# A two-layer streaming encoder: the first layer's program block ends without the GpSimd DMA drain

### What is the reference?

```python
def reference(...):
    ...
    for layer in range(DEPTH):
        if layer % 2 == 0:
            yp, pp, kp, vp = even_mixer(rmsnorm(xp, norm_pre[layer]), *wts)
            ys, ps, ks_, vs = even_mixer(rmsnorm(xs, norm_pre[layer]), *wts, ...)
        else:
            yp, cp, np_, mp = odd_mixer(rmsnorm(xp, norm_pre[layer]), *wts)
            ys, cs_, ns, ms = odd_mixer(rmsnorm(xs, norm_pre[layer]), *wts, state=...)
        xp = xp + rmsnorm(yp, norm_post[layer])
        xs = xs + rmsnorm(ys, norm_post[layer])

def odd_mixer(h, w_in, b_gate, gain, w_out, state=None):
    proj = h @ w_in
    q, k, v, o, z, gates = jnp.split(proj, [W, 2 * W, 3 * W, 4 * W, 5 * W], axis=-1)
    ...
    out = (hn * jax.nn.sigmoid(o) * jax.nn.silu(z)).astype(h.dtype)
    return out @ w_out, C, n, m
```

### What was edited?

The block of layer 0 is opened with an option by which its end contains no drain of GpSimd's DMA queue. The block's end still brings all five engines together, and all semaphore waits of the programs stay as they were.

```diff
-            with nc.Block() as block:
+            with nc.Block(no_gpsimd_drain=True) as block:
                 block.tensor(pe0)
                 block.scalar(act0)
                 block.vector(dve0)
```

### What did one profiled run look like?

One profiled execution on the slowest core, in us unless ns is written; L12 is line 12 of the kernel. 1 busy time (PEld: TensorE's weight loads), 2 busy tenths in 40 slices (PEclk: granted clock), 3 DMA queues, 4 the chain that ended last, 5 costly groups with the idle time before them and its releaser, 6 DMA issues.

```text
span 1750.6 us, 31468 instructions; the slowest of 8 cores (1738.9 to 1750.6 us)
## 1 busy us (share of the span) xinstructions
PE 1525.0 (87%) x9737; PEld 776.2 (44%) x9737; DVE 998.7 (57%) x2202; ACT 864.1 (49%) x1450; POOL 265.4 (15%) x500
## 2 busy tenths in 40 slices
PE   4599999999999977408899999999999999999984
PEld 2244444444444444204355454554545545454442
DVE  1056565666655555304367575775857758577573
ACT  3255656455565444115366454564555645555341
POOL 2021221303121123100011010110101101011010
PEclk9799999999999988759899999999999999999996
DMA  9811322222132218962111111111111111110111
GB/s 179 154 37 51 108 81 77 83 87 97 49 109 85 76 62 175 192 113 87 37 56 61 49 74 49 61 61 49 74 48 62 61 49 73 49 49 37 37 61 61
DMA packets 54995, 133.92 MB, mean 76 GB/s; under 512 B 11821, under 2 KB 23237, under 8 KB 54578
## 3 DMA queue, kind: packets, MB, share of 16 engines
q1 hardware_dynamic: 36194, 109.75, 17.9%
q0 software_dynamic: 18640, 22.17, 8.7%
HBM read 115.86 MB, written 38.21 MB: 88 GB/s over the span
## 4 chain that ended last, share of the span: by engine, by line
PE 48%; DVE 3%; issue 2%; ACT 1%; POOL 1%; DMA 0%; DVEq 0%; SPq 0%; ACTq 0%; POOLq 0%
PE pD L1586 39%; PE pD L1561 2%; PE pR L1637 2%; PE pS L1612 1%; PE pR L1642 1%; PE pS L1650 1%; PE pS L1626 1%; PE pU L1650 1%; DVE AC L1838 1%; DVE tz L1902 0%; DVE AC L1850 0%; DVE gmx L1852 0%; DVE AC L1862 0%; DMA C_p<-hc 0%; POOL ln L2033 0%
## 5 line engine op out<-in xcount | busy, mean ns | idle before, releaser
L1586 PE MATMUL pD<-WA,hT 128*128 128x512 bf16 (+1 forms) x1584 | 380.5, 381 | 1.1 <-DVE hT L1807 0.8
L773 PE MATMUL pD<-hT,WA 128*128 128x512 bf16 x1024 | 240.2, 384 | 9.8 <-DMA WA<-w0in 9.3
L1586 PEld LDWEIGHTS pD<-WA,hT 128*128 128x128 bf16 (+1 forms) x1584 | 151.6, 98 | 159.7 <-issue 9.0
L1003 ACT ACTIVATE ex<-pS 128x1024 bf16<-128x1024 f32 (+3 forms) x156 | 154.6, 991 | 55.2 <-PE pS L828 53.1
L1220 DVE TENSOR_TENSOR ex<-ex,WB 128x512 bf16<-128x512 bf16 (+2 forms) x156 | 78.3, 502 | 178.2 <-ACT ex L1003 177.5
L1586 PE MATMUL pD<-hT,WB 128*128 128x512 bf16 (+1 forms) x576 | 142.7, 402 | 29.2 <-DVE tz L1902 29.0
L773 PEld LDWEIGHTS pD<-hT,WA 128*128 128x128 bf16 x1024 | 95.7, 99 | 131.0 <-issue 28.0
L781 PE MATMUL pD<-WA,hT 128*128 128x512 bf16 x544 | 132.1, 388 | 19.4 <-DMA WA<-w0in 17.4
L788 PE MATMUL pD<-W0out,mixedT 128*128 128x512 bf16 (+1 forms) x528 | 133.0, 402 | 17.1 <-DVE mixedT L1228 15.8
L1586 PE MATMUL pD<-WB,outT 128*128 128x512 bf16 (+1 forms) x528 | 130.6, 389 | 2.3 <-DVE outT L1807 2.2
L1586 PE MATMUL pD<-WB,hT 128*128 128x512 bf16 (+1 forms) x528 | 124.6, 379 | 0.0
(11 more groups left out here) (217 smaller groups left out, 2469.3 us busy)
## 6 DMA issues: line engine op xcount, KB each, us to landing
xr<-x1d SPq DMA_DIRECT2D x32, 512.0 KB, 3.3
xq<-x1d SPq DMA_DIRECT2D x32, 512.0 KB, 4.2
yp<-xq SPq DMA_DIRECT2D x32, 512.0 KB, 2.9
xr<-xp SPq DMA_DIRECT2D x30, 512.0 KB, 4.0
xq<-xp SPq DMA_DIRECT2D x28, 512.0 KB, 4.6
x1d<-xq SPq DMA_DIRECT2D x28, 512.0 KB, 2.9
WA<-w0in POOLq DMA_DIRECT2D x6, 1024.0 KB, 49.6
WA<-w1in POOLq DMA_DIRECT2D x3, 2048.0 KB, 50.4
```

What stands on the lines that cost most here:

```text
L773: i = e.matmul(out=out, lhsT=W0[:, kc, co:co + 128], rhs=rhs[:, kc, :], start=kc == 0, stop=kc == 7)
L1003: e.activation(out=ex[:, b, :, c0:512], in_=pS[:, :, c0:512], func=AF.Exp, scale=0.125).then_inc(*S["a_exp"].tick(s[1:]))
L1586: i = e.matmul(out=out, lhsT=lhs, rhs=rhs, start=kc == 0, stop=kc == 7)
```

### What were the times without the change?

| | before |
|---|---|
| median of 3 runs | 1748.18 us (1745.09 to 1899.62) |
| profiled execution, own time | 1753.04 us |
| its span, slowest core (1) | 1750.6 us |
| spans of the 8 cores | 1738.9 to 1750.6 us |
| TensorE busy | 1525.0 us (87%) |
| mean granted TensorE clock, core 1 | 0.938 |

### Faster or slower?

About level: a run takes 0.39% less time than it did.

| | before | after |
|---|---|---|
| median of 15 runs, same chip | 1751.56 us | 1743.89 us |
| ratio to before, 95% interval | | 0.9961 [0.9946, 0.9975] |
| spans of the 8 cores, profiled execution | 1738.9 to 1750.6 us | 1731.2 to 1741.7 us |

The change made the kernel 0.4% faster, some 7 us. In some executions, of either kernel, the cores of one die ran at a lower granted clock and took longer; the medians contain them, the ratio does not.

A forecast was written before the change was run, and what follows sets the result against it. Data movement was taken to bound the layers' border: the wait goes, the transfers stay. Some 4 us saved at the gate projection plus 4 us behind it make 8 us, from 1748 to 1740 us, between 1725 and 1750.

The forecast's parts named there:

- Step 1: At the layers' border no engine computes and data movement bounds the stretch; the second layer can begin at about 725 us.
- Step 2: Wg, behind v and out in GpSimd's queue, can't land before 778.4 plus the 4.1 us it takes itself.
- Step 3: Layer 1's first loads, 3 MB, fall among full DMA engines: up to 19 us, partly hidden; Wg lands likeliest 790.
- Step 4: Just behind the gate, part of TensorE's idle time (5.6 us in one stretch) goes too: another 4 us.
- The alternative: If Wg weren't held behind the weights, v would be the next limit and the gain some 20 to 30 us.

### Why was the prediction right: the wait moved from the drain to the loads behind it?

The change lets layer 1 begin without waiting until the last weight load has landed. The kernel went from 1751.56 to 1743.89 us (ratio 0.9961 [0.9946, 0.9975]), and 1740 us, between 1725 and 1750, was predicted: a gain of 8 us, 4 ahead of the gate projection and 4 behind it, against some 7 measured.

**The main cause of the small gain.** The drain was a wait for data movement, and the data still has to move. GpSimd's idle time at the layers' border fell from 56.68 to 8.80 us, so on core 1 layer 1 starts 48 us sooner, counted from layer 0's last matmuls (64.3 us before: 779.43 less 715.09; 16.5 after: 727.74 less 711.28). But TensorE's gate projection then waits 39.41 us for the gate weights Wg, two loads of 8 KB that take a median of 51.7 us to land instead of 4.1. Another 4 us go to a wait for ScalarE (4.76 us instead of 0.80), which itself waits for a tile of x1d. That leaves 4.3 us at the gate on core 1, 4.6 as a mean of the eight cores. The experiment that shows the cause: with Wg loaded early the gate began 35.0 us after layer 0's last matmuls instead of 72.2 (means of the eight cores).

**Step 1, that no engine computes at the border and data movement bounds it: right.** The DMA engines' share is 1.05 and 1.03 in the first 28 us of the new wait; before the change it was 1.02 from 740 to 755 us and 0.75 from 755 to 772. The start of layer 1, put at about 725 us, was too early: it came at 727.74 after layer 0 had ended 3.8 us sooner, so at 731.5 on the time axis of before, just after layer 0's last store to x1d had landed. That cost nothing, since Wg landed later still.

**Step 2, that Wg would stand behind v and out in GpSimd's queue, and land 4.1 us after out at the soonest: right in its effect.** The second of Wg's loads landed 0.7 us after w1out, the load of out, on core 1, and the first sooner still. Predicted was a gate projection at about 790 us against 794.57. It came at 786.45 on core 1, where layer 0 had ended 3.8 us sooner in that profile; taken from layer 0's last matmuls it is 790. Loaded ahead of the big matrices, on the same queue, the same weights landed in 4.5 us on that core, but the DMA engines' share was only 0.61 then. So the runs don't separate how much of the 51.7 us is the order in the queue and how much the full DMA engines.

**Step 3, that layer 1's own loads delay the weights by up to 19 us, partly hidden: right.** Wg's likeliest landing, 790, lies 7.5 us above the 782.5 it would have without that delay. w1out took 59.0 us from issue to landing before, 68.2 after (means of eight cores), and 57.0 with layer 1's loads held back until it had landed. So the price of the overlap is 9 to 11 us of the 48 won.

The Trainium skill, in "DMA: Bandwidth & Descriptors", section "Issuing engines are not separate DMA queues", says that transfers issued by different engines run on the same 16 DMA engines and interleave. The trace agrees: a 512 KB tile of x1d on SyncE's queue took up to 38.2 us on core 1 in this stretch, while the median of all loads of such tiles in layer 1 is 3.3 us.

**Step 4, another 4 us from the work behind the gate: mis-sized.** The stretch from layer 0's last matmuls to the sample chunk's state transposes shrank by 6.3 us (147.9 to 141.6, means of the eight cores), 4.6 of them ahead of the gate, so 1.7 lie behind it. The prediction took a part of TensorE's idle time there, 5.6 us in one stretch, for a want of loads. On core 1 most of it is not: waits for VectorE's tz (3.2 us), ScalarE's hc (2.7) and h (1.8) stayed, and these are results of other engines, not loads; only one wait for ScalarE fell much, from 2.6 to 0.7 us. And the prediction had no term for TensorE's clock. During the wait for Wg the granted clock is 0.50 on core 1, the level of 1.2 GHz. Before the change TensorE came out of its idle time at that clock too, but spent the slow start on the projections ahead of the gate, and the gate followed without a long wait. Now the long wait lies between them, and the matmuls from the gate to the sample chunk's v run at a mean clock of 0.83 instead of 0.87 and take 17.1 us instead of 16.0 (means of the eight cores). That took back 1.2 of the 1.9 us of idle time saved there. So the gain came near the forecast though the second half of its sum measured less than half of what was predicted. The base was taken as 1748 us, where the longer series has 1751.56, so the forecast time is 4 us off and the forecast gain about 1.

**The alternative, that without Wg's wait v would be the next limit and the gain 20 to 30 us: wrong.** With Wg loaded early the gain over before was 12 us (ratio 0.9931). The next wait was not for a weight: ScalarE stood 34.16 us at the sum of squares of a prompt tile, whose load SyncE had issued among the full DMA engines, and TensorE 28.38 us behind it. With that operation put later too, the kernel came to 1728.58 us (0.9864), a gain of 24 us, and TensorE next waited 22.00 us for the sample stream's states. v had landed some 10 us before that wait ended, and held nobody; that this gain lies between 20 and 30 us is luck, for it took a second edit, and v was not its limit. With the sum of squares put later but Wg left late the time didn't move (0.9959). So several waits lay side by side under the drain, ending at about 786, 780 and 778 us on core 1, in different executions; each counts only when those that end later are gone.

**What the drain itself cost.** With Wg loaded early and the drain kept the time was that of before (0.9998 [0.9985, 1.001]). So the early load pays only once the drain is gone, though removing the drain alone gave 0.4% of the 3% that its idle time seemed to offer.

### What carries over to other kernels?

Before a global wait is taken out, list what each engine waits for next, in its program order, and when each of these loads lands: the wait that ends last sets the gain, not the idle time on the page. Ask also at what clock TensorE comes out of the wait that is left. A small load that the start of a stage needs belongs ahead of the big ones in its queue, and an operation that needs a late tile belongs behind the work that doesn't. Loads that move into a stretch of full DMA engines are paid for by the loads that are there already, here by 9 to 11 us.

### What did the runs show of the hardware?

In these traces a load's time to landing depended on the moment far more than on its size: 8 KB took 4.1 us with hardly anything else on the move (3 GB/s) and 51.7 among full DMA engines, behind two 2 MB loads. Loads of one queue did not always land in the order of issue: on core 1 after the change the first of the two Wg loads to land did so 47.0 us after its issue, at 776.9 at the latest, while w1out, issued 16 us before it on the same queue, landed at 785.6, both by the profile's landing times. The Trainium skill says in "DMA: Bandwidth & Descriptors", section "Two DMAs through the same engine are not ordered", that nothing orders DMAs across the 16 engines, and this agrees. And the end of a burst is ragged: in the last 11.45 us before Wg was there, only 0.34 of the DMA engines' time was used. Whether a few engines lag or all of them work part of the time, and why, no run here shows.
